# Layer 1's latent attention of the prompt, rewritten as one program of four head pairs

## The chip, the cores and the metric

The kernel runs on one core of a Trainium2 chip. The metric is the device time of one execution in microseconds; the kernel before took 3314.13 us in the median of 3 runs (3310.51 to 3316.46).

## The reference, cut to what matters

One inference step of a two-layer decoder, for a prompt of 1024 tokens and for 8 samples of 4 new tokens (32 rows) that share the weights. Layer 0 mixes by window attention and retention, layer 1 by multi-head latent attention; each is followed by a gated MLP. The rewritten stage is the prompt's part of layer 1:

```python
cq = rmsnorm(h @ w_dq, g_q)                      # (1024, 384)
q = (cq @ w_uq).reshape(B, S, 8, 128 + 64)       # 8 heads: 128 plain, 64 rotary
q_rope = rope(q[..., 128:], pos)
kv = h @ w_dkv
c_kv = rmsnorm(kv[..., :256], g_kv)              # the latent, 256 wide
k_rope = rope(kv[..., None, 256:], pos)          # one rotary key for all heads
q_lat = einsum('bshn,chn->bshc', q_nope, w_uk)   # the queries against the latent
s = (q_lat . c + q_rope . k_rope) * MLA_SCALE    # causal
p = softmax(s); o_lat = p @ c
o = einsum('bshc,chv->bshv', o_lat, w_uv)        # then w_o
```

For the prompt the kernel forms keys (`c_kv @ w_uk`) and values (`c_kv @ w_uv`) of 128 columns for each head instead, which gives the same scores and outputs. The samples need `q_lat` and their rotary queries, which this stage also leaves behind. All is float32.

## The kernel before, in words

Five engines run programs of their own and wait for each other by semaphores. TensorE multiplies into eight PSUM banks, ScalarE and VectorE empty them, SP issues the DMAs. Each `nc.Block()` is a set of such programs, and all engines wait for each other at its end. The activations lie transposed, features on the 128 partitions and tokens along the free dimension, in tiles of 352 (three of them make 1024 + 32 tokens).

`trunk` calls the stages in order: layer 0's mixer `MixerAb` and the samples' window attention `WindowSamples`, the MLP, then for layer 1 `latents` (norm, latents and query latents), `latent_attention` (prompt), `latent_samples` (samples over their pages of cache), the MLP and the output.

`latent_attention` loops over the 8 heads: seven turns of a hardware loop and one more head, each its own block. A head begins with its projections (L2397 rotary and plain queries, L2402 keys). The rotary columns are projected twice, once with swapped halves, to 128 columns together; VectorE multiplies them by a table of cosines and sines in one operation (L2464), and the sum over both halves falls out of the scores, since the rotary keys `krT` lie twice on the partitions. Then `Attention.tensor` goes through the 8 query blocks of 128 tokens: scores of block u (L1075), transposes of the probabilities of block u-1 (L1086, L1093), weighing of the values by block u-2 (L1104). VectorE adds the causal table, negates and takes the maximum (L1153), ScalarE takes exp and its sum (L1126), both copy transposes back to SBUF (L1135, L1162). VectorE scales each output by the inverse sum (L1171), and 8 transposes at the head's end turn the outputs (L1110). Values (L2409), the turned `w_uk` (L2414) and the samples' queries (L2419, L2422, which folds the two rotary halves) fill the first steps. SP loads the next head's weights during a head (L2360 to L2364); the first head's, with the tables, at the start of the stage.

`MixerAb` in layer 0 does its window attention by pairs of heads: the heads' 64 features lie on the lower and the upper partitions (L1452), softmax outputs are scaled before their transposes (L1854, L1463), and one long projection tile of later work (L1430) stands in each step between the scores and both heads' transposes. It uses the memory of the residual `xT` as its scratch: `x_spill` holds a copy from L1209 until `WindowSamples` reads it back (L2042) for the MLP.

`latents` begins with a block (L405 to L420) in which VectorE applies the norm and SP issues the loads of its weights (L2215 to L2219). `latent_samples` begins with SP loading the page table (L2611); VectorE works out row numbers from it (L2808), and all gathers of GpSimd depend on them.

`WindowSamples.load` (L1963) brings, for each sample, 384 old and 512 recent rows of 2 KB into seven groups of 128; the recent rows go to partition p of group k from row 128 k + p.

## Time and profile before

| | us |
|---|---|
| median of 3 runs | 3314.13 |
| profiled execution, its own time | 3321.08 |
| its span | 3319.5 |
| TensorE busy | 3042.8 (92%) |
| VectorE busy | 1401.6 (42%) |
| ScalarE busy | 850.8 (26%) |

A busy time counts an engine's instructions of data, and passes of TensorE overlap, so that the end of a group of passes hangs over by a tail of about 0.1 to 0.2 us. A float32 product is two passes in the profile. The granted clock is given as a share of 2.4 GHz; 0.50 is 1.2 GHz. In a timeline a row merges like instructions: start, time from the first start to the last end, engine, line, tiles, shape, count, and in brackets how long the engine sat idle before and what released it.

### The profile page before, as it was taken

How to read it: one execution, taken by the hardware profiler on the slowest of the kernel's cores; microseconds unless marked ns; L12 is line 12 of the kernel's file. 1: busy time of each engine (PE TensorE's matmuls, PEld its weight loads, DVE VectorE, ACT ScalarE, POOL GpSimd, SP SyncE). 2: the span in 40 equal slices, each digit the busy share in tenths (PEclk: the TensorE clock that was granted, in tenths of full speed). 3: DMA queues.
4: the chain of work that ended last, by engine and by line, in shares of the span. 5: the costliest groups of instructions: out<-in, count | busy, mean ns of one | idle time of the engine just before them, and what ended most of it. 6: DMA issues, size and time to landing. Idle time of an engine off the chain costs nothing. (4 is left out here: it accounts for less than half of the span.)

```text
span 3319.5 us, 50909 instructions
## 1 busy us (share of the span) xinstructions
PE 3042.8 (92%) x20466; PEld 2757.9 (83%) x20466; DVE 1401.6 (42%) x2689; ACT 850.8 (26%) x1580; POOL 305.1 (9%) x289
## 2 busy tenths in 40 slices
PE   2899999889999999999789999878898999999997
PEld 2888899679999999999556666655698999999997
DVE  4244444444554444544313232233336444444445
ACT  3344311232221211212113232223223111221113
POOL 3210123003000000000100000032122000000002
PEclk6899999899999999999899999989899999999998
DMA  3212111671888311110110000065222111211101
GB/s 125 81 46 65 46 46 40 221 256 54 278 303 305 124 38 38 41 60 3 39 38 16 8 16 16 3 236 188 100 64 64 51 38 38 63 38 51 38 26 55
DMA packets 211822, 278.44 MB, mean 84 GB/s; under 512 B 16138, under 2 KB 179812, under 8 KB 206244
## 3 DMA queue, kind: packets, MB, share of 16 engines
q1 hardware_dynamic: 203240, 167.63, 16.1%
q0 software_dynamic: 8448, 108.93, 9.1%
q8 instruction: 96, 1.57, 0.2%
q14 instruction: 38, 0.31, 0.0%
HBM read 259.37 MB, written 84.07 MB: 103 GB/s over the span
## 5 line engine op out<-in xcount | busy, mean ns | idle before, releaser
L804 PE MATMUL psum<-mlp_halves,w_up 128*128 128x352 f32 x6336 | 1021.8, 323 | 17.3 <-DVE mlp_halves L522 13.9
L804 PEld LDWEIGHTS psum<-mlp_halves,w_up 128*128 128x128 f32 x6336 | 1016.5, 189 | 20.2 <-DVE mlp_halves L522 15.3
L842 PE MATMUL psum<-acts,w_down 128*128 128x352 f32 x3168 | 516.4, 323 | 7.8 <-DVE xT L985 6.4
L842 PEld LDWEIGHTS psum<-acts,w_down 128*128 128x128 f32 x3168 | 510.4, 189 | 10.4 <-DVE xT L985 7.6
L1430 PE MATMUL psum<-h_ab,w_in_halves 128*128 128x352 f32 x2016 | 341.8, 326 | 38.3 <-POOL w_in_halves L1730 37.3
L985 DVE TENSOR_TENSOR xT<-xT,psum 128x352 f32<-128x352 f32 x528 | 274.5, 520 | 238.7 <-PE psum L842 238.7
L1430 PEld LDWEIGHTS psum<-h_ab,w_in_halves 128*128 128x128 f32 x2016 | 323.1, 189 | 52.6 <-POOL w_in_halves L1730 37.8
L891 ACT CAST acts<-window 128x1056 fp32r<-128x1056 f32 x44 | 47.4, 1077 | 709.0 <-PE psum L842 572.3
L469 POOL TENSOR_TENSOR norm_temps<-norm_temps 128x352 f32<-128x352 f32 x72 | 76.4, 1074 | 1436.3 <-ACT norm_temps L460 1433.4
L604 PE MATMUL psum<-mlp_halves,project_w 128*128 128x352 f32 x1152 | 189.1, 327 | 12.7 <-DVE project_w L632 12.7
L604 PEld LDWEIGHTS psum<-mlp_halves,project_w 128*128 128x128 f32 x1152 | 187.8, 192 | 13.3 <-DVE project_w L632 12.9
L970 DVE TENSOR_TENSOR window<-psum,conv 128x352 f32<-128x352 f32 x132 | 67.3, 513 | 236.2 <-PE psum L804 181.4
L952 DVE TENSOR_SCALAR conv<-window,taps_sb 128x1072 f32<-128x1072 f32 x44 | 36.8, 837 | 235.5 <-ACT window L883 235.5
L1153 DVE CUSTOM_DVE_ANT_0 latent_neg_scores<-psum,hT 128x128 f32<-128x128 f32 (+3 forms) x64 | 48.2, 753 | 177.4 <-issue 168.3
L2397 PE MATMUL psum<-cqT,w_q_head 128*128 128x352 f32 x288 | 94.1, 489 | 23.0 <-PEq L2377 12.1
L730 DVE TENSOR_TENSOR w_up<-mlp_raw,w_up 128x2048 fp32r<-128x2048 f32 x44 | 100.9, 2292 | 25.8 <-ACT w_up L723 25.8
L2658 PE MATMUL psum<-ident_sb,pages_sb 128*128 128x128 f32 x512 | 72.4, 292 | 41.3 <-DMA pages_sb<-in_cache_c_kv,page_rows_sb 15.3
L2658 PEld LDWEIGHTS psum<-ident_sb,pages_sb 128*128 128x128 f32 x512 | 59.3, 149 | 55.6 <-issue 24.9
L2397 PEld LDWEIGHTS psum<-cqT,w_q_head 128*128 128x128 f32 x288 | 57.5, 202 | 56.8 <-issue 19.6
L2764 DVE COPY hT<-psum 128x512 f32<-128x512 f32 x79 | 54.1, 690 | 101.2 <-PE psum L2658 52.5
L886 ACT ACTIVATE conv<-conv 128x1072 f32<-128x1072 f32 x44 | 48.4, 1101 | 187.0 <-DVE conv L963 187.0
L1730 POOL TENSOR_TENSOR w_in_halves<-w_in_raw,w_in_halves 128x1024 fp32r<-128x1024 f32 x28 | 66.5, 2377 | 317.5 <-ACT w_in_halves L1598 317.5
(319 smaller groups left out, 3446.1 us busy)
## 6 DMA issues: line engine op xcount, KB each, us to landing
mlp_raw<-in_w_up SPq DMA_DIRECT2D x88, 512.0 KB, 5.2
out_new_a_k_s<-in_cache_a_k POOLq DMA_DIRECT2D x8, 4088.0 KB, 14.8
out_new_a_v_s<-in_cache_a_v POOLq DMA_DIRECT2D x8, 4088.0 KB, 15.0
mlp_raw<-in_w_down SPq DMA_DIRECT2D x22, 1024.0 KB, 6.6
w_in_raw<-in_w_in_ab SPq DMA_DIRECT2D x28, 512.0 KB, 4.7
ws_k_rows<-in_cache_a_k SPq DMA_DIRECT2D x8, 1024.0 KB, 11.7
ws_v_rows<-in_cache_a_v SPq DMA_DIRECT2D x8, 1024.0 KB, 11.9
ws_k_rows<-in_cache_a_k SPq DMA_DIRECT2D x24, 256.0 KB, 8.1
```

What stands on the lines that cost most here:

```text
L469: self.c.nc.gpsimd.tensor_tensor(self.gather_to[:, n, :], self.gather_to[:, n, :], self.slot(o, n), ALU.add).then_inc(norm.gathered, 1)
L604: mm = nc.tensor.matmul(c.bank[self.bank_of(o, n)][:, 0:TILE], self.weights[o % 2][:, wx, k, :], self.halves[:, x, k, tokens_of(n)], start ...
L730: self.c.nc.vector.tensor_tensor(lo, self.raw[:, 0:2, :].rearrange("p a n -> p (a n)"), hi.bitcast(F32), ALU.subtract).then_inc(self.up_sp ...
L804: mm = nc.tensor.matmul(c.bank[TILES * part + n][:, 0:TILE], w_up[s][:, w, part, k, :], h[:, x, k, tokens_of(n)], start=k + w + x == 0, st ...
L842: mm = nc.tensor.matmul(c.bank[6 + t % 2][:, 0:TILE], w_down[:, w, s, o * P:(o + 1) * P], acts[s][:, x, tokens_of(n)], start=s + w + x == ...
L970: nc.vector.tensor_tensor(product(s)[:, n * TILE:n * TILE + m], c.bank[TILES + n][:, 0:m], conv[s][:, n * TILE:n * TILE + m], ALU.mult).th ...
L985: nc.vector.tensor_tensor(x, x, c.bank[6 + t % 2][:, 0:TILE], ALU.add).then_inc(self.added, 1)
L1430: mm = nc.tensor.matmul(c.bank[tile_bank(t)][:, 0:TILE], halves[ch % 2][:, x, j, :], h[:, y, j, tokens_of(n)], start=j + x + y == 0, stop= ...
L1730: nc.gpsimd.tensor_tensor(halves[ch % 2][:, 1].rearrange("p k n -> p (k n)"), raw[:, ch % 2].rearrange("p k n -> p (k n)"), halves[ch % 2] ...
L2397: mm = nc.tensor.matmul(c.bank[first + n][:, 0:TILE], w_q[:, j, columns], cqT[:, j, tokens_of(n)], start=j == 0, stop=j == QC - 1)
L2658: mm = nc.tensor.transpose(bank_of(u)[:, j * P:(j + 1) * P], keys, c.ident[:])
L2764: copy(to, bank_of(u)).then_inc(copied[x], 1)
```

## The change

`Attention` and `latent_attention` go; a class `LatentAttention` takes their place, in one block for all of the stage, unrolled over 4 pairs of heads.

Its order on TensorE in a pair: in step s the scores of block s for both heads, in step 0 the samples' queries and in step 1 the next pair's turned `w_uk`, then the transposes of block s-1 of head 0, a tile of the next pair's projections, the transposes of head 1, another tile in steps 0 to 6, and the weighing of block s-2. A pair has 17 tiles (3 rotary, 6 query, 4 key, 4 value); pair 0's stand ahead of all, and the last pair has none to place. All tiles after pair 0's go through bank 7.

The rotary columns of both heads make one projection of 128 columns. VectorE multiplies it by the cosines and, quarter by quarter, by the sines into a second buffer; GpSimd adds the two. In the scores the full-height plain part of both heads is followed by the half-height rotary part of both, for each chunk of up to 512 keys. Probabilities are scaled before their transposes; the weighing has the values as its stationary side, so its outputs need no turning. The transposes of a block go by units of four to banks 4 and 5 in turn, and ScalarE and VectorE copy them in turn. The loads of both weights' buffers are 6 DMAs a pair.

Probabilities and their transposes lie in the memory of `xT`. So the block of the norm in `latents` now also issues the copy to `x_spill`, pair 0's weights and three tables, and `latent_samples` begins with the read-back, ahead of the page table; its semaphore is awaited by the MLP. One more `c.open()` stands ahead of `latents`.

In layer 0 the recent window rows change their places: partition p takes rows 4p to 4p+3 of the 512, one piece of 8 KB, and the bias table is reordered to match.

```diff
-    key = np.concatenate([old, np.arange(A_BUF - 512, A_BUF)])
+    key = np.concatenate([old, A_BUF - 512 + np.arange(512).reshape(P, 4).T.reshape(512)])
...
-        recent = self.caches[x][b, A_BUF - 512:A_BUF].rearrange("(k p) n -> p k n", p=P)
+        recent = self.caches[x][b, A_BUF - 512:A_BUF].rearrange("(p k) n -> p k n", p=P)
...
             sp.dma_start(rope[:], d["mla_rope"]).then_inc(in_ready, 16)
+            attention.first_loads(sp)
...
+    def load(self, sp, i):
+
+        s = i % 2
+        for e in range(2):
+            sp.dma_start(self.w_qr[s][:, :, e, :], self.uq[:, :, 2 * i + e, C_NOPE:]).then_inc(self.loaded[s], 16)
+            sp.dma_start(self.w_q[s][:, :, e, :], self.uq[:, :, 2 * i + e, 0:C_NOPE]).then_inc(self.loaded[s], 16)
+        sp.dma_start(self.w_uk[s][:].rearrange("p k h n -> p k (h n)"),
+                     self.uk[:, :, 2 * i:2 * i + 2].rearrange("p k h n -> p k (h n)")).then_inc(self.loaded[s], 16)
+        sp.dma_start(self.w_uv[s][:].rearrange("p k h n -> p k (h n)"),
+                     self.uv[:, :, 2 * i:2 * i + 2].rearrange("p k h n -> p k (h n)")).then_inc(self.loaded[s], 16)
+
+    def first_loads(self, sp):
+        d = self.c.d
+        sp.dma_start(self.c.spill, self.c.xT[:]).then_inc(self.spilled, 16)
+        self.load(sp, 0)
+        for dst, name in ((self.cos, "q_cos"), (self.sin, "q_sin"), (self.causal, "causal")):
+            sp.dma_start(dst[:], d[name]).then_inc(self.tables_in, 16)
...
+        def tile_bank(t):
+            return 7 if t >= PER_PAIR else (7, 6, 3, 2, 1, 0)[t % 6]
...
+                def score(i, b):
...
+                    pe.wait_ge(biased, START + score_index(i, b, 0))
+                    for at in range(0, (b + 1) * P, 512):
+                        keys = slice(at, min(at + 512, (b + 1) * P))
+                        last = keys.stop == (b + 1) * P
+                        n = keys.stop - at
+                        for e in range(2):
+                            nc.tensor.matmul(c.bank[2 * e + at // 512][:, 0:n], mix[:, 2 * i + e, block_of(b)], k[i % 2][:, e, keys], start=True, stop=False)
+                        for e in range(2):
+                            mm = nc.tensor.matmul(c.bank[2 * e + at // 512][:, 0:n], qr[i % 2][half(e), block_of(b)], krT[half(e), keys],
+                                                  start=False, stop=True)
+                            if last:
+                                mm.then_inc(scored, 1)
+
+                def turn_probs(i, b, e):
+                    pe.wait_ge(normed, START + score_index(i, b, e) + 1)
+                    for g in range(b // 4 + 1):
+                        u = unit_number["probs", i, b, e, g]
+                        claim(u)
+                        for kb in range(4 * g, min(4 * g + 4, b + 1)):
+                            mm = nc.tensor.transpose(unit_bank(u)[:, (kb % 4) * P:(kb % 4 + 1) * P], probs[:, score_index(i, b, e) % 4, kb * P:(kb + 1) * P], c.ident[:])
+                        mm.then_inc(turned, 1)
...
+                for i in range(PAIRS):
+                    more = i + 1 < PAIRS
+                    for step in range(QB + 2):
+                        if step < QB:
+                            score(i, step)
                         if step == 0:
+                            absorb(i, 0)
+                            absorb(i, 1)
+                        if step == 1 and more:
+                            turn_uk(i + 1, 0)
+                            turn_uk(i + 1, 1)
+                        if 1 <= step <= QB:
+                            turn_probs(i, step - 1, 0)
+                        if more:
+                            project(fill_tiles(i, step)[0])
+                        if 1 <= step <= QB:
+                            turn_probs(i, step - 1, 1)
+                        if more and step < LATE:
+                            project(fill_tiles(i, step)[1])
+                        if step >= 2:
+                            weigh(i, step - 2)
...
+                        nc.vector.tensor_tensor(qr[i % 2][:, tokens_of(n)], source[:, 0:TILE], self.cos[:, tokens_of(n)], ALU.mult)
+                        for head in range(2):
+                            for x in range(2):
+                                here, there = (slice(C_ROPE * head + HALF * y, C_ROPE * head + HALF * y + HALF) for y in (x, 1 - x))
+                                turn = nc.vector.tensor_tensor(by[there, m % 2], source[here, 0:TILE], self.sin[here, tokens_of(n)], ALU.mult)
+                        turn.then_inc(rope_turned, 1)
...
             @block.sync
             def _(sp):
+                sp.dma_start(c.xT[:], c.spill).then_inc(c.restored, 16)
                 for part_of in range(SUBS):
```

## Rows read from the trace of the kernel before

**Rows 1.** Windows: length, busy time and count by engine, clock, DMA share, GB/s.
```profile
660.00:700.00 40.00, 35.78 (x540) 28.10 (x530) 18.76 (x48) 17.69 (x31) 0.84 (x4) 0.96 1.06 387
704.00:714.00 10.00, 6.61 (x160) 4.89 (x152) 3.13 (x11) 1.97 (x4) 0.00 (x0) 1.00 0.98 407
1718.00:1728.00 10.00, 0.00 (x0) 0.00 (x0) 0.00 (x0) 0.00 (x0) 0.00 (x0) 0.50 0.71 205
1728.00:2150.00 422.00, 390.11 (x1984) 274.88 (x1984) 118.52 (x400) 121.75 (x279) 0.00 (x0) 0.98 0.05 13
```

**Rows 2.** Waits of TensorE, latent attention: us in total, times, longest.
```profile
PE psum L2397 <- PEq L2377: 12.1, 7, 1.8
PE psum L2397 <- DMA w_uv_head<-in_w_uv: 10.9, 1, 10.9
PE psum L1086 <- ACT latent_probs_T L1135: 9.0, 8, 1.1
PE psum L1075 <- ACT mla_k L2443: 5.5, 8, 0.8
PE psum L1110 <- DVE latent_attention_out L1171: 4.1, 8, 0.5
```

**Rows 3.** Timeline of TensorE, second head and the start of the third.
```profile
1781.98 10.91 PE L2397 MATMUL psum<-cqT,w_q_head 128*128 128x352 f32 x36 [1.78 <-PEq L2377]
...
1802.66 0.30 PE L2422 MATMUL psum<-mla_qr,fold_sb 128*64 128x32 f32 x2
...
1821.94 1.02 PE L1075 MATMUL psum<-krT,mla_qr 128*128 128x512 f32 x2
...
1831.13 1.09 PE L1110 MATMUL psum<-ident_sb,latent_attention_out 128*128 128x128 f32 x8 [0.52 <-DVE latent_attention_out L1171]
1834.01 6.39 PE L2397 MATMUL psum<-cqT,w_q_head 128*128 128x352 f32 x15 [1.78 <-PEq L2377]
```

**Rows 4.** Timeline of TensorE, layer 0, step 7 of the last pair.
```profile
384.42 1.99 PE L1452 MATMUL psum<-ab_turned,mix 64*128 64x512 f32 x8
386.34 4.09 PE L1430 MATMUL psum<-h_ab,w_in_halves 128*128 128x352 f32 x24
...
391.63 0.95 PE L1463 MATMUL psum<-ident_sb,xT 128*128 128x128 f32 x7 [0.44 <-ACT ab_probs_T L1654]
```

**Rows 5.** Timeline of VectorE, layer 0: a rotary product, then step 7.
```profile
365.39 0.52 DVE L1823 TENSOR_TENSOR xT<-psum,norm_scale 64x352 f32<-64x352 f32 x1
...
390.33 0.75 DVE L1854 TENSOR_SCALAR xT<-xT 128x1024 f32<-128x1024 f32 x1
391.23 0.56 DVE L1810 COPY ab_probs_T<-psum 128x384 f32<-128x384 f32 x1
```

**Rows 6.** Timeline of ScalarE, layer 0, step 7.
```profile
388.86 1.16 ACT L1674 ACTIVATE xT<-xT 128x1024 f32<-128x1024 f32 x1
...
390.90 0.59 ACT L1654 COPY ab_probs_T<-psum 128x512 f32<-128x512 f32 x1
```

**Rows 7.** Timeline of SP's queue: start, us that the issue took.
```profile
692.22 7.64 SPq L566 DMA_DIRECT2D project_raw<-in_w_out_ab  x2
...
1607.62 1.69 SPq L2217 DMA_DIRECT2D lat_g_rows<-in_g_q  x1
...
1723.48 0.38 SPq L2360 DMA_DIRECT2D w_q_head<-in_w_uq  x1
```

**Rows 8.** Timeline, block of the norm in `latents`: its start and what follows.
```profile
1606.58 11.99 DVE L415 SCALAR_TENSOR_TENSOR hT<-xT,gains_sb,norm_scale 128x352 f32<-128x352 f32 x24 [1.44 <-PEq L193]
...
1618.87 2.46 PE L2237 MATMUL psum<-lat_g_rows,ones_sb 1*128 1x320 f32 x4 [16.70 <-PEq L409]
```

**Rows 9.** Timeline, start of the samples' stage.
```profile
2152.89 1.84 SPq L2611 DMA_DIRECT2D page_found_sb<-in_page_table  x4
...
2157.04 0.63 DVE L2808 TENSOR_SCALAR page_rows_sb<-page_found_sb,page_first_sb 128x8 int32<-128x8 int32 x4 [7.19 <-DMA page_first_sb<-in_page_first]
```

**Rows 10.** DMA issues: KB, us from issue to landing.
```profile
xT<-x_spill SPq DMA_DIRECT2D x1, 4224.0 KB, 16.5
```

More of the change, by code:

```diff
@@ L2177, in _, with latents @@
                         nc.vector.scalar_tensor_tensor(out[:], c.bank[OUT][:, 0:P], inverse[:, b - 1:b], self.own_head[:], ALU.mult, ALU.mult).then_inc(normed, 1)
-def latents(c, norm, cqT, cT, krT, c_rows, kr, stored):
+def latents(c, norm, cqT, cT, krT, c_rows, kr, stored, attention):
     nc, d = c.nc, c.d
@@ new lines, in copy_unit @@
+            def copy_unit(eng, copy, x, name):
+                u = unit_number[name]
+                if copier(u) != x:
+                    return
+                eng.wait_ge(turned, START + u + 1)
+                if name[0] == "uk":
+                    cp = copy(w_ukT[:, name[2], :], unit_bank(u)[:, 0:C_KV])
+                elif name[0] == "lat":
+                    cp = copy(q_lat[:, :, 2 * name[1] + name[2], :], unit_bank(u)[:, 0:LC * SAMPLES].rearrange("p (j t) -> p j t", j=LC))
+                else:
+                    _, i, b, e, g = name
+                    n = min(4, b + 1 - 4 * g)
+                    eng.wait_ge(valued, START + max(0, QB * i + b - 1))
+                    cp = copy(probs_T[:, score_index(i, b, e) % 4, 4 * g:4 * g + n, :].rearrange("p k q -> p (k q)"), unit_bank(u)[:, 0:n * P])
+                cp.then_inc(copied[x], 1)
```

555 lines of the change are left out of this document (281 added, 274 removed).

## The prediction

> **What bounds the kernel now.** I read the page first: TensorE is by far the busiest engine, and the slices of the latent attention are as full as the rest. Then the windows by stage. The latent attention of the prompt, the stage that is rewritten, runs from 1728 to 2150 us with TensorE busy for 390 of 422 us at a mean clock of 0.98; ahead of it lie 10 us with no engine at work [rows 1], and behind it the sample stage waits for its page table [rows 9]. So a gain must come from TensorE work that goes, or from its idle time inside and around this stage. The list of waits splits the idle time inside: 12.1 us at the loop's edge between heads, 9.0 for the last block's copied transposes, 5.5 for the copied keys, 4.1 for the last scaled outputs, 30.7 in all, and 10.9 once for the first weights [rows 2]. TensorE's timeline gives the prices of single pieces [rows 3], and layer 0's attention, which already runs head pairs in a like shape, shows how such a step behaves [rows 4 to 6].
>
> **Work that goes.** In a head the query and rotary tiles take 36 passes in 10.91 us less the last one's tail of 0.16, so 10.75; half of them are for rotary columns, 5.38 us [rows 3]. One rotary projection now serves two heads: 4 x 5.38 = 21.5 us less. The rotary scores of one head cost 1.02 us less that tail, 0.86, for 512 keys [rows 3], so 1.72 for block 7, and over all blocks (36 eighths) 7.74 us a head, 15.5 a pair. Two heads on the two halves of the rows, in layer 0, cost 1.92 us for block 7 (384.42 to 386.34) [rows 4], 0.20 above one head alone. For a pair I get 7.74 + 12 x 0.20 = 10.15, taking the 0.20 for each of 12 key chunks, as full-height scores now stand between them. Bounds: 7.74 (no surcharge) and 15.5 (nothing side by side). Less by 4 x 5.35 = 21.4 us.
>
> The Trainium skill, TensorEngine Tiling (Array Packing), section Key Properties, says that changing the tiling mode drains TensorE. That speaks against this order, which changes mode 24 times a pair where the old stage never did in its scores; the 0.20 us of the row is how I price it, and the trace agrees that the price is above nothing.
>
> The turning back of outputs goes: 8 passes in 1.09 us less a tail of 0.2, so 0.9 x 8 = 7.2 us [rows 3]. The folding of the samples' rotary queries goes: 0.30 less 0.06 of tail, x 8 = 1.9 us [rows 3]. Values, keys, transposes and weighing keep their columns. Work: -52.0 us.
>
> **Waits that go.** The four kinds inside, -30.7 us [rows 2]. Of the 10.9 us ahead of the first head, the part after the first issue at 1723.48 goes, since pair 0's weights are loaded two stages earlier: TensorE starts near 1723.8 in place of 1728.2, -4.4 us [rows 2, 7].
>
> **Waits that come.** In a pair with filling, TensorE's order in step s is scores(s), transposes of head 0 of block s-1, tile A, transposes of head 1, tile B, weighing(s-2). I count t from the end of scores(s).
>
> Steps 0 and 1 hold three rotary tiles, all in bank 7. Each is freed by five VectorE operations at 0.53 us from start to start (0.52 busy) [rows 5], 2.65 us, where there were one. TensorE waits for it, with the hand-overs, 2.9 us after the first tile, 0.8 after the second (scores and turned weights of 1.9 us lie between), and 3.0 after the third, where VectorE comes late from its softmax work: 6.7 us.
>
> Steps 2 to 4: tile B waits until ScalarE has emptied A, and ScalarE first does both exps and a copy. From the layer-0 rows for block 7 (scores done 386.34, second exp from 388.86 to 390.02, its sum 0.09 later) the exps end at t=3.77 [rows 4, 6]; by the lengths for fewer keys they end at 1.9, 2.3 and 2.6 in these steps. With the copy (0.37, 0.48, 0.59) and the taking (0.46) B starts at 2.95, 3.4, 3.9 where TensorE comes at 2.3, 2.45, 2.7: 2.8 us.
>
> Steps 5 to 7: the second head's transposes need both banks back, bank 4 by ScalarE after the exps, bank 5 by VectorE after both scalings. In step 7 ScalarE's copy (0.59) ends at 4.36 and VectorE's (scaled by 4.74, copy 0.56) at 5.45 [rows 5, 6]; TensorE comes at 0.75 + 1.75 = 2.5. It loses 2.0 and 0.5. Layer 0 puts its copies and transposes behind the long tile and loses 0.44 there [rows 4]. Steps 5 to 7 give 1.6 + 2.1 + 2.5 = 6.2 us. A filled pair: 15.7 us, three of them 47.1. The last pair has no tiles to cover this: 3.4 + 3.8 + 4.2 in steps 5 to 7, 0.7 behind: 12.1 us. Pair 0's projections stand alone, 0.9 us for the last taking. Together +60.1 us. Bounds: 30 (copies come as in layer 0, 0.44 to 0.66 a step, rotary tiles as counted) to 80.
>
> **Clock.** In the old stage 0.98 of 422 us means about 17 us at 1.2 GHz, a loss of 8.4 us; one such fall, after idle bits of 0.52 and 1.78 us, took 15 passes 6.39 us instead of 4.5, so a fall costs 2 us [rows 1, 3]. I add 3 us for more and longer gaps. Bounds: -8 to +28.
>
> Attention stage: -52.0 - 30.7 - 4.4 + 60.1 + 3 = -24.0 us.
>
> **DMAs that move.** (a) The latents stage now also issues the spill of x (4.2 MB), six weight loads and three tables within the block of its norm. TensorE waits for all engines at that block's end and starts at 1618.87 [rows 8]. SP had its last long issue behind it at 1609.3 [rows 7]. But SP stalls when much is queued: behind two loads of 1024 short pieces each an issue of one row took 1.69 us, and two issues took 7.64 us behind the window rows [rows 7]. Pieces outstanding there were near 2048. Here the spill stands behind 2200 pieces and ahead of 2432. It moves 4.3 MB at the 407 GB/s of [rows 1], 10.6 us, so from 1617.5 to 1628; only then do the last issues fit, and SP is through at 1629.5: +11 us. Bounds 0 (issues never stall) and 11. I take 8, near the stall rows.
>
> (b) x is read back at the head of the sample stage, ahead of the page table. Before, the table was issued at 2152.89 and the row numbers began at 2157.04 [rows 9]; all gathers hang on them. If the transfers go in order, they come 10.6 us less the 1 us of overlap later: +9.5 us. Bounds 0 and 13 (16.5 us to landing for the same transfer behind 1 MB [rows 10], less 3). Nothing covers this: all engines wait there.
>
> The Trainium skill, DMA: Bandwidth & Descriptors, section Queues, rings and completion order, says that each DMA engine consumes a queue's descriptors in ring order. It speaks against the place of the read-back; by it (b) stands as summed, and without it (b) would be near 0. No run here shows a short load right behind a long one; the landing of [rows 10] fits such an order.
>
> (c) One more opening barrier: +1 us, as the 1.44 us before the plain norm [rows 8]. (d) The recent window rows arrive as 8 KB pieces: their stage moves 387 GB/s with the engines full, large pieces went at 407 [rows 1], and four sevenths of the bytes change: 3% of 48 saturated us, 1.4, and about 1 ahead of it: -2.4 us (0 to -5). Removing the read-back there leaves nothing late, it landed before it was needed.
>
> **Sum.** -24.0 + 8 + 9.5 + 1 - 2.4 = -7.9 us. The profiled execution took 3321.1 us (span 3319.5), 7 above the median 3314.13; I apply the difference to the median: 3306 us.
>
> **Rivals.**
> *The DMAs cost nothing:* SP isn't held and page table and read-back share the engines. Then 17.5 us come back: 3289 us. For it: the spill's own issue in layer 0 was short. Against: the 7.64 us.
> *The clock decides, slower:* each of the longer gaps lets it fall. A filled pair has five of 1.6 to 3 us, the last pair three: 18 falls x 2 = 36, less the old 8.4, +27.6 in place of +3: 3331 us. The case turns slower than before beyond the bound from 13 falls. For it: the row after the head's edge. Against: by its loss of 8.4 us the old stage had about four falls for eight edges of such gaps.
> *The scores don't run side by side:* +21.4: 3327 us, slower too. Against: layer 0 does the same with half-height passes; for: there nothing full-height stands between.
> *The gaps are half as long,* since layer 0's are under 0.7: 3286 us.
> *It doesn't do what it says:* the filled tiles only move the stalls and everything evens out, 3312 us.
>
> **How the numbers follow.** What can be told from no change here is 0.2%, 6.6 us. Forecast (3298 to 3316) 0.38, DMAs free 0.22, clock 0.18, scores apart 0.07, shorter gaps 0.10, even 0.05. Faster: half of the forecast, all of the two gains but 0.03: 0.19 + 0.22 + 0.07 = 0.48. Slower: a fifth of the forecast (0.08), clock less 0.02, and scores: 0.31. Same is the rest, 0.21. The range 3282 to 3332 takes in the rivals on both sides.
>
> **What would show it.** The first rotary pass of the latent attention within 0.5 us of the barrier; the stage near 400 us; the half-height scores busy for about half as long; waits of projections for VectorE's rotary products and of transposes for the copies; SP late at the norm block's end; the page rows' first operation 13 us after the stage's first issue. Wrong if these last two show the old times, or if the granted clock of the stage is under 0.93.

## The result, and the profile of the kernel after

The changed kernel takes 3319.95 us (median of 24 runs, 3316.87 to 3326.21), the kernel before 3315.05 us in the same session (24 runs, 3309.92 to 3320.01). The ratio is 1.0017, with a 95% interval of 1.0011 to 1.0024: slower by 0.17%, inside what I had called no change (0.2%), where 3306 us was forecast, with faster the likeliest outcome (0.48). The profiled execution took 3321.7 us with a span of 3320.2; before it was 3321.08 and 3319.5.

A difference this small hides large ones. The windows of the attention stage, with the columns of [rows 1], from TensorE's first to its last pass there:

```profile
1727.06:2143.72 416.66, 363.35 (x1704) 235.82 (x1704) 156.43 (x460) 107.69 (x256) 11.15 (x12) 0.94 0.03 9
```

Before, TensorE was busy for 390 of the stage's 421 us at a clock of 0.98 [rows 1]; now it is busy for 363 of 417 us at 0.94. So 27 us of busy time went, 22 of waiting came, and what is left runs on a slower clock. TensorE's waits from 1600 to 2160 us (total, times, longest), to be held against [rows 2]:

```profile
PE psum L2077 <- PEq L409: 27.4, 1, 27.4
PE psum L2375 <- ACT xT L2432: 22.6, 13, 3.4
PE psum L2314 <- DVE mla_by L2510: 16.2, 6, 2.8
PE psum L2375 <- ACT mla_w_ukT L2425: 6.7, 3, 2.7
PE psum L2314 <- PEq L193: 5.3, 1, 5.3
PE psum L2314 <- ACT mix L2449: 2.5, 6, 0.5
PE psum L2317 <- ACT mix L2449: 2.2, 3, 0.7
```

Of the old kinds of wait the loop's edge, the copied keys and the last scaled outputs are gone. The wait of transposes (L2375) for ScalarE's copy of the transposes before them has stayed in kind and grown, from 9.0 us to 22.6. New are the transposes' wait for its copy of the turned w_uk, and that of tiles for its taking of the tile before (L2314 and L2317 behind L2449); tiles (L2314) wait for the rotary products of VectorE that free bank 7. TensorE's timeline shows the last pair's step 7 (start, us, line, what it does, idle before it and who ended that):

```profile
2120.35 1.13 PE L2364 MATMUL psum<-krT,mla_qr 64*128 64x512 f32 x4
2121.41 1.98 PE L2362 MATMUL psum<-mla_k,mix 128*128 128x512 f32 x4
...
2124.38 0.98 PE L2375 MATMUL psum<-ident_sb,xT 128*128 128x128 f32 x7
2128.76 1.79 PE L2375 MATMUL psum<-ident_sb,xT 128*128 128x128 f32 x7 [3.40 <-ACT xT L2432]
2130.34 3.56 PE L2387 MATMUL psum<-xT,mla_v 128*128 128x128 f32 x24
```

The rotary scores of two heads do run side by side: 512 keys of both take 1.06 us (2120.35 to 2121.41) where one head alone took 0.86. After 3.40 us of idling the clock has fallen: seven transposes take 1.79 us that took 0.98 before the gap. The windows of that place have the granted clock in the third column from the end:

```profile
2128.00:2130.00 2.00, 1.24 (x6) 1.06 (x7) 1.38 (x3) 0.73 (x4) 0.00 (x0) 0.61 0.00 0
2130.00:2132.00 2.00, 2.00 (x12) 2.00 (x11) 0.56 (x1) 0.47 (x1) 0.00 (x0) 0.54 0.00 0
```

Outside the stage, two timelines answer to [rows 7 to 9]. At the norm block of the latents, SP's queue and then TensorE:

```profile
1604.42 0.43 SPq L2193 DMA_DIRECT2D x_spill<-xT  x1
...
1608.27 10.99 SPq L2185 DMA_DIRECT2D w_q<-in_w_uq  x1
...
1623.44 2.47 PE L2077 MATMUL psum<-lat_g_rows,ones_sb 1*128 1x320 f32 x4 [27.38 <-PEq L409]
```

At the head of the sample stage, SP's queue, VectorE and TensorE:

```profile
2147.08 0.35 SPq L2695 DMA_DIRECT2D xT<-x_spill  x1
...
2149.66 6.72 SPq L2699 DMA_DIRECT2D page_first_sb<-in_page_first  x1
...
2161.38 0.63 DVE L2894 TENSOR_SCALAR page_rows_sb<-page_found_sb,page_first_sb 128x8 int32<-128x8 int32 x4 [24.43 <-DMA page_first_sb<-in_page_first]
...
2168.24 3.65 PE L2744 MATMUL psum<-ident_sb,pages_sb 128*128 128x128 f32 x16 [24.52 <-DMA pages_sb<-in_cache_c_kv,page_rows_sb]
```

SP stood 10.99 us at one issue, behind the spill, and TensorE left the norm block 4.6 us later than before (1623.44 against 1618.87) though everything up to there was 6.1 us ahead: 10.7 us lost. In the sample stage the first row numbers came 14.3 us after the first issue where it had been 4.15 [rows 9], and TensorE, which ended the attention 5.4 us ahead of the kernel before, began the samples 3.9 behind it: 9.25 us lost.

Laid side by side, the two traces give for the places that the change touches: window stage -4.65 us, norm block +10.7, attention's start -5.55, attention -4.2, sample start +9.25; together +5.55, against +4.9 between the medians. The rest, mostly stages whose code is the same, differs by -4.9 between the two profiled executions, so that their own times are only 0.6 apart; the trace of before is of an execution 6.0 us above its median, that of after 1.8.

Inside the attention I split the stage in a second way, used for all kernels below: I read it in windows of 1 us, and half of the busy time at the lower level of the clock is the loss to the clock; busy time less that loss is the work at full clock. "Low spells" is how often a window under 0.98 followed one that was not.

| kernel | stage, us | idle | clock loss | low spells | work at full clock | stage clock |
|---|---|---|---|---|---|---|
| before | 420.9 | 30.8 | 6.9 | 4 | 383.2 | 0.98 |
| after | 416.7 | 53.3 | 22.7 | 13 | 340.7 | 0.94 |
| forecast of after | 401.3 | 60 | 10 | - | 331 | - |

### The profile page after: what moved, and what is told of

Read it like the earlier page. It is cut to its first block and busy times, and to the rows that moved or that the text cites. A ratio compares the mean times of both kernels' runs of the same rounds, so it can differ in the third digit from the quotient of the medians.

```text
span 3320.2 us, 49674 instructions
## 1 busy us (share of the span) xinstructions
PE 3010.2 (91%) x20186; PEld 2714.0 (82%) x20186; DVE 1439.4 (43%) x2749; ACT 837.2 (25%) x1558; POOL 316.6 (10%) x301
## 5 line engine op out<-in xcount | busy, mean ns | idle before, releaser
L804 PE MATMUL psum<-mlp_halves,w_up 128*128 128x352 f32 x6336 | 1019.8, 323 | 17.7 <-DVE mlp_halves L522 14.3
L1269 PE MATMUL psum<-h_ab,w_in_halves 128*128 128x352 f32 x2016 | 340.7, 326 | 37.8 <-POOL w_in_halves L1569 36.7
L2535 DVE CUSTOM_DVE_ANT_0 xT<-psum,mla_causal 128x128 f32<-128x128 f32 (+7 forms) x64 | 46.1, 753 | 139.0 <-issue 138.9
L2466 ACT ACTIVATE xT<-xT,mla_neg_max 128x128 f32<-128x128 f32 (+7 forms) x64 | 49.1, 768 | 154.4 <-DVE mla_neg_max L2535 154.4
L723 ACT CAST w_up<-mlp_raw 128x2048 fp32r<-128x2048 f32 x44 | 83.9, 1906 | 4.6 <-DMA mlp_raw<-in_w_up 4.6
```

Source lines behind the costliest of these rows:

```text
L723: self.c.nc.scalar.copy(self.w_up[s][:, 0].rearrange("p a k n -> p (a k n)"), self.raw[:, 0:2, :].rearrange("p a n -> p (a n)")).then_inc( ...
L804: mm = nc.tensor.matmul(c.bank[TILES * part + n][:, 0:TILE], w_up[s][:, w, part, k, :], h[:, x, k, tokens_of(n)], start=k + w + x == 0, st ...
L1269: mm = nc.tensor.matmul(c.bank[tile_bank(t)][:, 0:TILE], halves[ch % 2][:, x, j, :], h[:, y, j, tokens_of(n)], start=j + x + y == 0, stop= ...
```

## The experiments

My theory after the two traces: the change brings the work down by 42 us, and four separate costs give it back: new waits in the attention, each made by one place in TensorE's order; the clock, which falls behind these waits; SP's stall at the norm block; the read-back of x. The rival of each is that the wait only moves when its place is changed. All kernels below are the kernel after with the edit shown; times are medians, to be held against 3319.95 us, and ratios are to the runs of the kernel before of the same session (1.0017, 1.0011 to 1.0024, for the kernel after). Where two intervals touch, the text says so. Each trace is of one execution.

**Loads in the latents' own program.**

```
         def load(sp):
             ...
-            attention.first_loads(sp)
 ...
             def _(sp):
+                attention.first_loads(sp)
                 sp.wait_ge(normed, START + BLOCKS)
```

> The kernel after, with the spill of xT and the first loads of the attention (w_qr, w_q, w_uk, w_uv of pair 0, cos, sin, causal) issued at the start of the latents' own program, not in the norm block ahead of it. Theory (SyncE stands 10.99 us at the first w_q load behind the pieces of the spill, and the end of the norm block waits for SyncE): the norm block ends 10 to 11 us earlier, TensorE's wait at the latents' first weights falls from 27.4 to about 17 us, the attention starts without a new wait since these loads have the latents' some 100 us to land in, and the time falls by 10: about 3310 us. Rival 1 (the block's end waits for the landing of w_dq and w_dkv, which stand ahead in the same queue, not for SyncE): less than 2 us gained. Rival 2 (the spill then collides with the weights of the latents or comes so late that the attention's first waits grow): norm block -10, but the attention's start moves by under 5.

3310.99 us (3306.61 to 3317.56), ratio 0.9986 (0.9978 to 0.9995): 9 us faster. TensorE's wait and SP's issue:

```profile
PE psum L2077 <- PEq L409: 17.3, 1, 17.3
```

```profile
1612.74 8.05 SPq L2185 DMA_DIRECT2D w_q<-in_w_uq  x1
```

The wait fell by 10 us; the stall is still there, 8.05 us long, but nobody waits for SP in that program. The theory holds. The 17.3 us that are left compare with 16.7 before [rows 8], so about 0.6 of the 10.7 us is the added opening.

**The spill behind the loads.** The same `first_loads`, in the norm block, with the spill of xT as its last issue.

> The kernel after, with the spill of xT issued behind the first loads of the attention, still in the norm block, not ahead of them. Issued in the latents' own program instead, all of them together gave 9 us, and SyncE still stood 8.05 us at the second w_q, out of the way. Theory (the queue takes no more pieces until older ones are through, and it is the spill's 4.3 MB, 10 us of transfer, that stands ahead of the small pieces): with the spill last, SyncE's longest issue falls from 10.99 to 2 to 5 us, the norm block ends 6 to 9 us earlier, and the time is 3311 to 3314. Rival 1 (the number of pieces alone decides: some 4600 are issued in either order, so some must wait for the same transfers ahead, w_dq and w_dkv): the stall moves to another issue, 8 us or more, time 3318 to 3321. Rival 2 (VectorE's start in the attention waits for the late spill): norm block early, attention late.

3310.98 us (3306.25 to 3317.63), ratio 0.9987 (0.9978 to 0.9996). Timelines of SP's queue and TensorE:

```profile
1614.72 0.43 SPq L2196 DMA_DIRECT2D x_spill<-xT  x1
...
1615.60 2.46 PE L2077 MATMUL psum<-lat_g_rows,ones_sb 1*128 1x320 f32 x4 [18.24 <-PEq L409]
```

The longest of the block's issues now takes 1.82 us (at g_q), and SP is through at 1615.15. The same transfers in another order cost nearly nothing: what SP waits for is not their number but the long transfer that stands ahead of the small pieces. The gain is at the upper end of the expectation, and Rival 1 falls. So does Rival 2: the attention begins behind the same 5.3 us of idling as in the kernel after.

**The read-back behind the small loads.** `sp.dma_start(c.xT[:], c.spill)` moved behind page table, page_first, new_causal and same_query.

> The kernel after, with the read-back of xT in the sample stage issued behind the four small loads (page table, page_first, new_causal, same_query) instead of ahead of them. Theory (the read-back fills the queue, and the page table waits behind its 4.3 MB): the first DVE operation on page_first comes some 5 to 6 us after the stage's start instead of 14, and the time falls by 9.25 us, what the stage's start lost between the two traces: about 3310.7 us against 3319.95. Rival 1 (the page table is no longer what starts the stage; TensorE's first samples work waits for something else that the read-back or the new layout holds): the small loads come early, but TensorE's start moves by under 3 us, time 3317 to 3320. Rival 2 (the read-back itself is needed soon, so putting it later gives the gain back at the end of the stage): start -9, end of the sample stage 0 to -3.

3321.29 us (3316.12 to 3328.91), ratio 1.0021 (1.0012 to 1.0030): nothing gained, and my theory for this cost was incomplete. Timelines, then a window of the DMA engines' share:

```profile
2145.65 0.43 SPq L2701 DMA_DIRECT2D xT<-x_spill  x1
...
2146.48 0.63 DVE L2894 TENSOR_SCALAR page_rows_sb<-page_found_sb,page_first_sb 128x8 int32<-128x8 int32 x4 [14.26 <-DMA page_first_sb<-in_page_first]
...
2147.32 0.56 SPq L2703 DMA_DIRECT2D ls_qr<-ls_qr  x1
...
2161.24 3.65 PE L2744 MATMUL psum<-ident_sb,pages_sb 128*128 128x128 f32 x16 [22.27 <-DMA ls_qr<-ls_qr]
```

```profile
2155.00:2170.00 15.00, 8.76 (x81) 7.90 (x82) 3.46 (x5) 2.93 (x5) 4.39 (x5) 0.67 0.98 402
```

The row numbers now come 4.14 us after the first issue (2142.34), as in the kernel before. But from there to TensorE it takes 14.8 us (2146.48 to 2161.24), where it is 6.9 in the kernel after and 7.3 in the one before. TensorE waits for two transfers there, and both are late. The one that its row names, since it came last, is `ls_qr`: 64 KB that SP issues at 2147.32, behind the read-back in its own queue, and that land after 13.8 us, at 2161.15; in the kernel after they took 2.0. The other is GpSimd's first gather of pages, in a queue of its own: by the updates of its semaphore it was complete at 2160.97, 13.6 us after its issue (2147.40), where it took 5.8 in the kernel after. So by this trace TensorE would have waited as long, but for 0.2 us, with `ls_qr` ahead of the read-back. From the first issue to TensorE it is 18.9 us against 21.2: 2.3 of the 9.25 come back in the trace, none in the time. The 4.3 MB stand in the way of whatever is asked for next, in their own queue or in another.

The Trainium skill, DMA: Bandwidth & Descriptors, section Queues, rings and completion order, says besides the order within a ring that an engine takes turns between the queues that have work. The trace agrees with both: `ls_qr`, behind the read-back in one queue, landed 1.5 us after it (2161.15 against 2159.63), and the gathers, in another queue, took over twice as long beside it, their packets running among those of the read-back from 2152.3 on.

**The read-back late in the stage.**

```
-                sp.dma_start(c.xT[:], c.spill).then_inc(c.restored, 16)
                 for part_of in range(SUBS):
                 ...
+                sp.wait_ge(scored, START + 8)
+                sp.dma_start(c.xT[:], c.spill).then_inc(c.restored, 16)
                 sp.wait_ge(scored, START + ROUNDS)
```

> The kernel after, with the read-back of xT issued once TensorE has scored eight rounds of the sample stage. Issued behind the small loads it gained nothing: the page rows were ready 15 us earlier, but the first gathered pages then took 14.8 us from there to TensorE's first transposes, where they take 6.9 in the kernel after and 7.3 in the one before, the DMA share being 0.98 to 2170. Theory (the 4.3 MB of the read-back cost 8 to 10 us of the DMA engines before the stage's first pages, in whatever order; later in the stage the engines are 0.34 to 0.7 busy and hide it): TensorE starts 11 to 12 us after the stage's first issue, as in the kernel before, instead of 21, and the time falls by 7 to 9 against the kernel after. Rival (the stage is bound by the sum of its transfers, so the price is only paid later): the start is early, the stage's end moves by under 3 us, time 3317 to 3320.

3311.57 us (3305.95 to 3319.57), ratio 0.9990 (0.9981 to 0.9999): 8.4 us faster. Timelines of SP's queue and TensorE:

```profile
2144.33 1.82 SPq L2696 DMA_DIRECT2D page_found_sb<-in_page_table  x4
...
2155.26 3.24 PE L2745 MATMUL psum<-ident_sb,pages_sb 128*128 128x128 f32 x16 [14.29 <-DMA pages_sb<-in_cache_c_kv,page_rows_sb]
...
2206.53 0.33 SPq L2705 DMA_DIRECT2D xT<-x_spill  x1
```

TensorE starts 10.9 us after the first issue (11.5 before, 21.2 after), and the gain is not given back. The theory holds, the rival of a stage bound by its transfers falls. In this order `ls_qr` and the first gather both stand ahead of the read-back.

**Matmuls in the gaps.**

```
+                def keep(i, step, n):
+                    pe.wait_ge(out_taken, START + QB * i + max(0, step - 2))
+                    for _ in range(n):
+                        nc.tensor.matmul(c.bank[6][:, 256:512], c.ident[:], cT[:, 0, 0:256], start=True, stop=True)
 ...
                             turn_uk(i + 1, 1)
+                            keep(i, step, 4)
 ...
+                        if 5 <= step <= 7:
+                            keep(i, step, (2, 2, 3)[step - 5] if more else (5, 6, 6)[step - 5])
                         if 1 <= step <= QB:
                             turn_probs(i, step - 1, 1)
+                        if more and step < 2:
+                            keep(i, step, 4)
```

> The kernel after, with extra matmuls of 128x256 whose results nobody reads put into TensorE's longest gaps of the attention (four of them at each of three gaps in steps 0 and 1, two or three at steps 5 to 7 of a filled pair, five or six there in the last pair; each about 0.44 us at the full clock, less than the gap in sum). Between the traces the granted clock of the stage fell from 0.98 to 0.94, and the work took 16 us more for it. Theory 1 (the gaps of 1.4 to 3.4 us are what makes the clock fall): the stage's clock goes back to about 0.98, the work at half clock goes, and the time falls by 8 to 14 us for the same instructions otherwise. Theory 2 (the clock's falls come from elsewhere, or the gaps' own length is the whole price): clock stays at 0.94, time 0 to +5 us.

3306.03 us (3303.14 to 3313.26), ratio 0.9976 (0.9967 to 0.9985): 14 us faster, with 148 passes more. The stage in one window, and the same place of step 7 as above:

```profile
1724.88:2125.62 400.74, 377.72 (x1852) 250.42 (x1852) 156.52 (x460) 107.71 (x256) 11.16 (x12) 0.99 0.03 9
```

```profile
2107.31 0.98 PE L2375 MATMUL psum<-ident_sb,xT 128*128 128x128 f32 x7
2108.13 2.75 PE L2394 MATMUL psum<-cT,ident_sb 128*128 128x256 f32 x12
2111.70 0.63 PE L2375 MATMUL psum<-ident_sb,xT 128*128 128x128 f32 x4 [0.81 <-ACT xT L2442]
...
2112.97 2.84 PE L2387 MATMUL psum<-xT,mla_v 128*128 128x128 f32 x24
```

From the end of scores to the weighing it is 5.66 us (2107.31 to 2112.97) in place of 5.96, and the 24 passes of weighing take 2.84 us in place of 3.56. Over the stage the clock loss goes from 22.7 to 4.4 us, the low spells from 13 to 2; the fill lengthens the rest by 2.3, which together gives the 16.0 us that the stage is shorter. So the gaps do pull the clock down, and in the kernel after this costs 15.8 us more than before, on top of the 22.5 us that the gaps themselves grew. 18.3 us over 11 spells is 1.7 each.

**Weighing ahead of the second head's transposes.**

```
                         if more:
                             project(fill_tiles(i, step)[0])
+                        if step >= 2:
+                            weigh(i, step - 2)
                         if 1 <= step <= QB:
                             turn_probs(i, step - 1, 1)
                         if more and step < LATE:
                             project(fill_tiles(i, step)[1])
-                        if step >= 2:
-                            weigh(i, step - 2)
```

> The kernel after, with one move on TensorE alone: the weighing of the block before last stands ahead of the transposes of the second head, not behind them and the second tile; all other engines as they are. In the trace after, TensorE stands 22.6 us in 13 places at those transposes, for ScalarE's copy of the first head's. Theory (the order of the three pieces makes the wait, the second head's transposes follow too soon on the copy of the first's): most of the waits at steps 5 to 7 go, 4.3 us in each of seven pairs' worth of such rows and 9.4 in the last pair, together 15 to 20 us with what comes back in other places, and with them part of the clock's falls: time -12 to -25. Rival (ScalarE itself is late by its sum, exps before copies; the wait only moves to the next thing it releases, the output copy and the score of the next step): under 4 us gained, the idle time found at the next step's tiles.

3290.51 us (3287.86 to 3291.41), ratio 0.9922 (0.9909 to 0.9935): 29.4 us faster, by one move on one engine, more than the expectation's end of 25. TensorE's waits in the stage:

```profile
PE psum L2314 <- DVE mla_by L2510: 16.2, 6, 2.8
...
PE psum L2375 <- ACT xT L2432: 4.1, 6, 1.1
```

22.6 us became 4.1, and the waits of the tiles for ScalarE's taking (4.7 in all) went with them. Had ScalarE been behind by the sum of its work, as the rival has it, these would have grown; the transposes only came too soon.

**Rotary tiles second in their step.**

```
-        TILE_KINDS = ([("rope", 0, n) for n in range(TILES)] + [("q", e, n) for e in range(2) for n in range(TILES)] +
+        TILE_KINDS = ([("q" if x else "rope", 0, n) for n in range(TILES) for x in (1, 0)] + [("q", 1, n) for n in range(TILES)] +
```

> The kernel after, with the first six tiles of a pair in the order query 0, rotary 0, query 1, rotary 1, query 2, rotary 2 instead of three rotary and three query tiles: in the filling a rotary tile is then the second of its step, and VectorE, which sends its ScalarE-side copies first, has until the next step to free bank 7. In the trace after TensorE stands 16.2 us at six of the tiles behind a rotary tile (2.7 us each, two in each of three fillings). Theory (the place of the tile makes the wait): these rows fall under 4 us in all, some of it comes back at the copies of w_uk (6.7 us now), one or two falls of the clock go with each filling; time -12 to -18 against the kernel after. Rival (bank 7 is simply reused too soon by VectorE's rotary work, which is five operations long, wherever it stands): the rows keep over 10 us, time within 5 us.

3305.91 us (3302.79 to 3311.40), ratio 0.9973 (0.9963 to 0.9983): 14 us faster. TensorE's waits in the stage:

```profile
PE psum L2375 <- ACT mla_w_ukT L2425: 8.1, 3, 2.7
...
PE psum L2314 <- DVE mla_by L2510: 0.8, 3, 0.3
```

16.2 us became 0.8; 3.4 came back at ScalarE's taking (5.9 in 12 places, from 2.5) and 1.4 at w_uk.

**Both moves.**

> The two moves together: weighing ahead of the second head's transposes, and rotary tiles second in their step. The first alone gave 29 us against the kernel after (3290.5 against 3320.0), 23 of it idle time and 7 clock. Theory (two different waits, each paid where it stands): the gains add, less 2 to 4 us of clock that both would win: 3274 to 3280 us, and the attention's idle time falls from 53 to under 18 us. Rival (with the first gone, ScalarE or VectorE is the bound of these steps): 3284 to 3290.

3269.54 us (3263.11 to 3271.16), ratio 0.9860 (0.9846 to 0.9875): 50.4 us, 7 more than the two gains added (43.5), where I had expected 2 to 4 less. With four to eight runs of each kernel, which scatter over 4 to 9 us, the 7 is rough. The table below says where it is: each move alone leaves 9 or 11 low spells and 16 to 19 us of clock loss, both together 3 and 5.8, which is 6.4 us more than the two falls of the loss added. The idle time fell to 18.7 us, where I had expected under 18.

**Scores grouped by height.** The parts of both key chunks at full height first, then both rotary parts, on top of both moves:

```
                     for at in range(0, (b + 1) * P, 512):
                         ...
                         for e in range(2):
                             nc.tensor.matmul(... k[i % 2][:, e, keys], start=True, stop=False)
+                    for at in range(0, (b + 1) * P, 512):
+                        ...
                         for e in range(2):
                             mm = nc.tensor.matmul(... krT[half(e), keys], start=False, stop=True)
```

> The kernel with the two moves together (3269.5 us), in which blocks 4 to 7 now score the full-height parts of both key chunks first and then the half-height rotary parts of both, so that TensorE changes between the two heights twice a block and not four times: 16 pairs of changes fewer in the stage. In the trace of the two moves, at the full clock, two heads' 512 keys take 1.06 us at half height where one head's full-height ones take 0.86; a full-height chunk right behind a half-height one takes 1.91 instead of 1.72, and four transposes there 0.50 instead of 0.43. Theory (each change costs, 0.20 us going in and 0.07 to 0.19 going back; this is most of the 9.5 us by which the stage's work fell less than forecast): 16 x (0.20 + 0.10 to 0.19) = 4.8 to 6.2 us less: 3263 to 3265. Rival 1 (the surcharge belongs to the half-height passes themselves, by length): nothing, 3268 to 3271. Rival 2 (head 0's scores are complete later by then, about 1 us a block, and VectorE and ScalarE with them, which brings back waits at the copies): 0 to +6.

3264.09 us (3260.75 to 3272.57), ratio 0.9842 (0.9828 to 0.9855): 5.5 us below both moves, but the intervals overlap (0.9846 to 0.9875 there), so four and five runs don't show a gain in time. The traces show what changed. TensorE's timeline of one block with 1024 keys, first of both moves:

```profile
1827.25 1.88 PE L2362 MATMUL psum<-mla_k,mix 128*128 128x512 f32 x4
1829.06 1.13 PE L2364 MATMUL psum<-krT,mla_qr 64*128 64x512 f32 x4
1830.12 1.98 PE L2362 MATMUL psum<-mla_k,mix 128*128 128x512 f32 x4
1832.03 1.13 PE L2364 MATMUL psum<-krT,mla_qr 64*128 64x512 f32 x4
1833.09 0.98 PE L2375 MATMUL psum<-ident_sb,xT 128*128 128x128 f32 x7
```

and grouped:

```profile
1830.38 3.60 PE L2361 MATMUL psum<-mla_k,mix 128*128 128x512 f32 x8
1833.91 1.99 PE L2367 MATMUL psum<-krT,mla_qr 64*128 64x512 f32 x8
1835.83 0.99 PE L2378 MATMUL psum<-ident_sb,xT 128*128 128x128 f32 x7
```

The block's scores take 5.84 us (1827.25 to 1833.09) and 5.45 grouped. One pair of changes fewer is worth 0.39 us, x 16 blocks = 6.2; the stage's work at full clock fell by 6.5. For the work the theory holds: Rival 1 has it unchanged, and against Rival 2 the idle time is the same (18.7 us). The stage of this trace is only 3.5 us shorter, as it lost 3.1 us more to the clock; the trace is of the slowest of the five runs.

The Trainium skill, TensorEngine Tiling (Array Packing), section Key Properties, says that changing the tiling mode drains TensorE. These rows agree and give the size here. I take a row's time from its start to the next row's, so it holds what is lost ahead of that next row: 1.81 for 1.72 is 0.09 us ahead of the first half-height pass, 1.06 for 0.86 is 0.10 behind that pass and 0.10 ahead of the return, 1.91 for 1.72 is 0.10 behind the return and 0.09 ahead of the next change. The starts of single passes in the same trace bear this out: they follow each other at 0.43 or 0.42 us within one height and at 0.52 to 0.53 ahead of and behind each change. So a change costs about 0.20 us in either direction, 0.16 back where transposes follow. My expectation divides it otherwise (0.20 in, 0.07 to 0.19 back); the sum of a pair, 0.39, is the same.

**The window rows back.** The layout of the recent rows and the key table as in the kernel before.

> The kernel after, with the last 512 rows of each window cache laid out as before (512 rows of 2 KB, four to a partition in strides, in place of 128 runs of 8 KB) and the key table in the old order. Between the traces the sample stages of the window layers were 4.65 us shorter, where the prediction had 2.4, and TensorE's waits for ws_k_rows fell from 4.2 to 2.1 us. Theory (the longer runs are worth what the traces show): time +4 to +6 against the kernel after. Rival 1 (my own figure, half the waits): +2.4. Rival 2 (the traces differ there by chance, the stage ends on something else): within 1 us.

3325.30 us (3320.29 to 3329.01), ratio 1.0036 (1.0023 to 1.0049): 5.4 us slower, though the interval just touches that of the kernel after (up to 1.0024). TensorE's wait for these rows (2.1 us in the kernel after):

```profile
PE psum L1903 <- DMA ws_k_rows<-in_cache_a_k: 3.5, 3, 1.4
```

The longer runs help, and by more than my 2.4 as it looks: the trace shows 3.9, of which the stage itself 2.3 (81.1 us from TensorE's start to the MLP against 78.8) and its start 1.6 (10.55 us of idling against 8.91). The rest of the 5.4 I can't place, and five runs that scatter over 9 us don't fix it.

**All remedies.** Both moves, grouped scores, the first tile of step 1 ahead of the transposes, first loads in the latents' own program, read-back after eight rounds.

> All remedies together: weighing ahead of the second head's transposes, rotary tiles second in their step, both scores' chunks grouped by height, in step 1 the first tile ahead of the first head's transposes (TensorE stands 8.1 us in three places there for ScalarE's copy of w_uk), the spill and the first loads issued in the latents' own program, and the read-back of xT after eight scored rounds of the samples. Theory (the costs are separate, each at its own place): from 3269.5, -9 for the loads, -8 for the read-back, -5 for the grouping, -5 for step 1 with its clock: 3240 to 3246 us, 2.1 to 2.3% faster than the kernel before. Rival (the read-back or the loads meet something new that the longer stages hid; for one, the pages' gathers starting earlier than the latents' results are stored): 3250 to 3260.

3235.51 us (3231.56 to 3242.45), ratio 0.9763 (0.9750 to 0.9777): 2.4% faster than before, 84.4 us faster than the kernel after, 4.5 below the expectation. The stage, and four of the waits that are left:

```profile
1716.00:2063.78 347.78, 334.66 (x1704) 226.92 (x1704) 157.53 (x460) 105.14 (x256) 11.19 (x12) 0.99 0.04 10
```

```profile
PE psum L2314 <- PEq L193: 5.3, 1, 5.3
PE psum L2378 <- ACT xT L2437: 4.0, 6, 1.1
PE psum L2314 <- ACT mix L2454: 3.4, 6, 0.6
PE psum L2314 <- DVE mla_by L2515: 2.8, 6, 0.7
```

The wait for w_uk is gone. The waits left are 5.3 us ahead of the stage's first pass, for the barrier, and within it 4.0 for the copies of transposes and 6.2 at the tiles. Added up one by one, the parts give 55.9 (both moves and grouping) + 9.0 + 8.4 = 73.3. The other 11 I put down to step 1's tile, which was never run alone: the stage is 11.0 us shorter than in the trace of the grouping, with 5.6 less idle time and 6.4 less clock loss. The idle time is the wait for w_uk; of the clock loss some 3 us may be chance, since the trace of the grouping is of a slow run.

The last column falls a little with each gap that closes, since the tail of 0.1 to 0.2 us at a gap counts as busy; the 373.3 hold the 148 extra passes.

| kernel | median us | stage | idle | clock loss | low spells | work at full clock |
|---|---|---|---|---|---|---|
| after | 3319.95 | 416.7 | 53.3 | 22.7 | 13 | 340.7 |
| matmuls in the gaps | 3306.03 | 400.7 | 23.0 | 4.4 | 2 | 373.3 |
| weighing first | 3290.51 | 383.0 | 30.4 | 16.0 | 9 | 336.6 |
| rotary tiles second | 3305.91 | 403.1 | 42.6 | 18.9 | 11 | 341.5 |
| both moves | 3269.54 | 362.3 | 18.7 | 5.8 | 3 | 337.7 |
| both, grouped | 3264.09 | 358.8 | 18.7 | 8.9 | 4 | 331.2 |
| all remedies | 3235.51 | 347.8 | 13.1 | 2.5 | 1 | 332.2 |

## Why the prediction was wrong

The sum said -7.9 us; the places it spoke of gave +5.55 in the traces. Nearly all its mechanisms are there; the clock and the work had the wrong size, and they turned the sum.

**Clock: the step that failed.** I took +3 us and measured +15.8 (6.9 to 22.7), with 13 low spells for four. The price of 2 us a fall was near (22.7 over 13 is 1.75). The count was wrong: I had written that a filled pair has five gaps of 1.6 to 3 us and the last pair three, and that the old stage had four falls for eight edges of such gaps, and still added a lump of 3 instead of taking half or more of the 18 falls of my own rival. By that rival's working 13 falls would make the kernel slower by more than 6.6 us; 13 came, at a lower price, and it is 4.9 slower. The forecast's own gaps should have carried that price, and the matmuls in the gaps show that it is theirs: with the gaps filled the loss is 4.4 us.

**Work: -42.5 in place of -52.0.** The pieces that go went. What I mis-sized is the change between full and half height, at 0.20 x 12 a pair. The 0.20 of the layer-0 row [rows 4] is 0.10 behind the first half-height pass and 0.10 ahead of the return, half of each of the two changes, and I took it for all. What it leaves out is 0.09 ahead of each of the 12 half-height chunks, 0.10 behind the 4 returns to a full-height chunk and 0.06 behind the 8 returns to transposes: 2.0 us a pair, 8 of the missing 9.5. The grouped scores gave 6.5 of work back. The last 1.5 us stay open.

**Waits: 53.3 us in place of 60.1**, and of the right kind. A filled pair: the rotary tiles cost 5.4, and w_uk's copy, which I had not seen, 2.2, together 7.6 in place of 6.7; steps 2 to 4 1.6 (forecast 2.8); steps 5 to 7 4.5 (forecast 6.2). The last pair 10.3 (forecast 12.1). The layer-0 rows led well here; they were a little pessimistic.

**First weights** -5.55 (forecast -4.4). **Norm block with the opening** +10.7: my working had 11 + 1, and I then took 8 for the 11, after the stall row of 7.64 us, though the working gave no reason for less. The stall measured 10.99. **Read-back** +9.25 (forecast +9.5): the size was right and the mechanism half: I had it as an order within a queue, which is there (issued behind the read-back, the four page table loads landed only as it ended, 12.1 us after their issue in the median), but the same bytes also hold up gathers of another queue, and the experiment with the order reversed gained nothing. **Window rows** -4.65 (forecast -2.4), -5.4 by the experiment.

Of the rivals, "the DMAs cost nothing" and "the scores don't run side by side" are out. "The clock decides" was right in its mechanism; it had 18 falls at 2 us where 13 at 1.75 came, +27.6 where +15.8 was measured, and that is the 11 us by which its 3331 us overshot. The measured clock term lies between its figure and the forecast's. Work, clock and the norm block were 9.5 + 12.8 + 1.7 worse, waits, rows, start and read-back 6.9 + 2.25 + 1.15 + 0.25 better: 13.5 us, which is the difference between -7.9 and +5.55.

Two figures of the prediction don't follow from its own working. Gaps half as long are 30 us less, so that rival's time is 3276 and not 3286. And a fifth of the forecast's chance went to slower, though its band ends at 3316 and slower by 0.2% begins at 3320.8.

Of the signs that I named, the side-by-side scores, the waits, SP's lateness and the late row numbers (14.3 us for 13) were seen, and the first rotary pass follows the barrier. The stage "near 400 us" was not (417), and the clock was 0.94, just above the 0.93 that I had given as the mark of being wrong.

## What to carry to other kernels

When a kernel is rebuilt so that TensorE has less to do, count each wait that this uncovers twice: for its length, and for the clock behind it, at the price of a fall in the same trace; and look at the order of the pieces before the amount of work, since two changes of order gave 50 us where the rebuilt work had given 42. A stage-sized transfer cost nearly its whole length (9.25 of 10.6 us) where another load was needed soon after it, in its own queue or in another; here it cost next to nothing where the DMA engines had room and nobody was about to ask. Ahead of it, not behind it, belong the small loads that SP still has to issue. When half-height and full-height passes alternate, group them.

## What the runs showed of the hardware that I had not expected

- The clock's gains didn't add. Either move alone left 9 or 11 low spells, both together 3, and the sum of two gains of 29 and 14 us became 50. And useless matmuls in the gaps, 148 passes of them, made the kernel 14 us faster.
- A change between full and half height costs about 0.20 us in either direction, half of it ahead of the first pass of the new height and half behind that pass; one pair of changes is 0.39 us, and a row read from start to start shows only part of it.
- SP's stall depended on what stood ahead: 10.99 us at one issue behind a spill of 4.3 MB, none over 1.82 us with the same loads ahead of the spill.
- Beside the read-back of 4.3 MB, at a DMA share of 0.98, a gather in another queue took 13.6 us from issue to landing, and 64 KB behind it in its own queue 13.8; clear of it they took 5.8 and 2.0.
